# Encoder layer on eight cores: convolution by phases, a shorter selection, 20 stored weight chunks, residual rows on SyncE's queue

### What does this kernel compute?

```python
h = layer_norm(x, emb_ln_g, emb_ln_b)
proj = h @ w_in                                # 384 q | 256 kv | 32 rope | 1024 conv
attn = mla_attention(proj[..., :672])          # 8 heads, bidirectional
a, g = proj[..., 672:1184], proj[..., 1184:]
c = a * sigmoid(g)
c = depthwise_conv(c, conv_w, width=31, centred) + conv_b     # 512 channels
c = silu(layer_norm(c, conv_ln_g, conv_ln_b))
h = layer_norm(ALPHA * h + concat(attn, c) @ w_o, ln1_g, ln1_b)
aff = softmax(h @ w_router)                    # 16 experts
gates, idx = top_k(aff.T, 256)                 # each expert picks 256 tokens
y = (silu(h[idx] @ w_gate) * (h[idx] @ w_up)) @ w_down * gates
out = layer_norm(ALPHA * h + scatter_add(y, idx), ln2_g, ln2_b)
```

### Which lines change?

Tokens are loaded, kept and stored in the order of their position modulo 4 (four phases of 512). For the convolution 32 channels of all four phases share the 128 partitions, so that one product with a 128x128 weight tile covers four source and four destination phases: 9 products for each of 16 groups of 32 channels. The gated projection is written to a staging tile and spread to this layout by 16 DMAs, and the normed result is spread back by 16 more. The convolution's norm is done once over all tokens; the first block of latents is computed ahead of the convolution. The selection writes its counts directly in bf16, computes the new candidates beside the threshold, moves the gate preparation into waiting time, and counts positions with sums of the mask. Chunks 28 and 46 are no longer converted. The residual rows are stored from SyncE.

```diff
-PRE = [c for c in range(11, E * NCH) if c % 5 in (1, 3)]
-NC0, NC2, NC3 = 8, 10, 17
+NPH = 4
+TPH = S // NPH
+NG = 16
+NSH = 9
+HW = TPH + 2 * (NSH // 2)
+PRE = [c for c in range(11, E * NCH) if c % 5 in (1, 3) and c not in (28, 46)]
+NC0, NC2, NC3 = 6, 8, 15
...
+        def spread(b):
+            e.wait_ge(dve_hcp, 4 * b + 4)
+            for q in range(4):
+                e.dma_start(out=hph[b * 32:(b + 1) * 32, q::4, NSH // 2:NSH // 2 + TPH], in_=hst[b % 2][q * 32:(q + 1) * 32, :, :]).then_inc(ld_hph[b % 2], 16)
+
+        e.wait_ge(dve_hb, NT - 3)
         e.dma_start(out=wq_f[:], in_=wqb_d.rearrange("(k p) f -> p k f", p=128)).then_inc(ld_w, 16)
...
+    def sp_s1(e):
+        for p in range(4):
+            e.wait_ge(act_silu, NG)
+            for q in range(4):
+                e.dma_start(out=convT[q * 32:(q + 1) * 32, :, p * TPH:(p + 1) * TPH], in_=ct2[p * 32:(p + 1) * 32, q::4, 0:TPH]).then_inc(ld_conv_t, 16)
...
     def pe_s1(e):
         gate(e, end_s0)
+        e.wait_ge(pool_c, 4)
+        e.wait_ge(ld_wl, 16)
+        for c in range(4):
+            pe_latent(e, 0, c)
+        pe_sumsq_q(e, 0)
+        pe_latent(e, 0, 4)
         e.wait_ge(pool_edge, 2)
...
-                for k in range(31):
-                    i_ = e.matmul(bank(i % 2), lhsT=Dg[:, m * 31 + k, :], rhs=hcp[:, m, b * 512 + k:b * 512 + k + 512], start=(k == 0), stop=(k == 30))
-                i_.then_inc(pe_conv, 1)
...
+        for i in range(2):
+            e.wait_ge(ld_hph[i], 128)
+        for g in range(NG):
+            if g >= 2:
+                e.wait_ge(act_yc, g - 1)
+            for j in range(NSH):
+                i_ = e.matmul(bank(g % 2), lhsT=Dg[g // 8][:, g % 8, j * NPH:(j + 1) * NPH, :].rearrange("p d c -> p (d c)"), rhs=hph[:, g, j:j + TPH], start=(j == 0), stop=(j == NSH - 1))
+            i_.then_inc(pe_conv, 1)
+            if g == 1:
+                pe_sumsq_k(e, 0)
...
-            e.wait_ge(pool_r, 2 * t + 2)
-            e.dma_start(out=macc[t * 128:(t + 1) * 128, :], in_=xs[t][:]).then_inc(store_sem(t), 16)
...
+    def sp_s5(e):
+        for t in range(NT):
+            e.wait_ge(pool_r, 2 * t + 2)
+            e.dma_start(out=macc[t * 128:(t + 1) * 128, :], in_=xs[t][:]).then_inc(store_sem(t), 16)
...
-                e.tensor_scalar(out=junk[j][:], in0=A8[:], scalar1=cand[:, j:j + 1], scalar2=None, op0=ALU.is_ge, op1=ALU.add, accum_out=cnt[:, j:j + 1]).then_inc(dve_tk, 1)
-            e.wait_ge(dve_tk, n + 3)
-            e.tensor_copy(out=cnt2[:], in_=cnt[:]).then_inc(dve_tk, 1)
+                e.tensor_scalar(out=junk[j][:], in0=A8[:], scalar1=cand[:, j:j + 1], scalar2=None, op0=ALU.is_ge, op1=ALU.add, accum_out=cnt2[:, j:j + 1]).then_inc(dve_tk, 1)
...
+            if i < NX:
+                e.scalar_tensor_tensor(out=cand[:], in0=nge[:].to_broadcast([128, 3]), scalar=step, in1=jthr[:], op0=ALU.mult, op1=ALU.add).then_inc(dve_tk, 1)
+                e.scalar_tensor_tensor(out=thr[:], in0=nge[:], scalar=step, in1=thr[:], op0=ALU.mult, op1=ALU.add).then_inc(dve_tk, 1)
...
-        for t in range(NT):
-            for t2_ in range(t + 1):
-                lhs = ustr[:] if t2_ == t else onesb[:]
-                i_ = e.matmul(bank(5)[:, t * 16:(t + 1) * 16], lhsT=lhs, rhs=mask_tok[:, t2_ * 16:(t2_ + 1) * 16], start=(t2_ == 0), stop=(t2_ == t))
+        e.matmul(bank(5)[:, 0:NT * E], lhsT=identb[:], rhs=mask_tok[:], start=True, stop=False, skip_group_check=True)
+        for k in range(1, NPH):
+            e.matmul(pos_ps[:, k:NPH, :, :], lhsT=identb[:], rhs=mtv[:, 0:NPH - k, :, :], start=False, stop=False, skip_group_check=True)
```

More of the change, by code:

```diff
@@ L74, in release, with view @@
             self.pending.append(self.live.pop(id(t)))
+    def view(self, name, shape, dtype, tiles, skip=0):
+        spans = sorted(self.live[id(t)] for t in tiles)
+        for (a0, a1), (b0, b1) in zip(spans, spans[1:]):
+            assert a1 == b0
+        nbytes = 2 if dtype == BF16 else 4
+        for d_ in shape[1:]:
+            nbytes *= d_
+        assert spans[0][0] + skip + nbytes <= spans[-1][1]
+        self.n += 1
+        return self.nc.alloc_sbuf_tensor_at("%s_%d" % (name, self.n), list(shape), dtype, offset=spans[0][0] + skip)
     def over(self, name, shape, dtype, tiles):
@@ L162, in bankb, with token_rows @@
         return psum_b[:, i * 1024:(i + 1) * 1024]
+    def token_rows(rows, t):
+        return rows[t // 4, (t % 4) * 128:(t % 4 + 1) * 128, :]
     def gate(e, ends):
@@ L203, in build @@
     sinT = ar.alloc("sinT", [128, S], F32)
-    cw = ar.alloc("cw", [128, 4 * 31], F32)
-    Dg = ar.alloc("Dg", [128, 4 * 31, 128], BF16)
-    hcp = ar.alloc("hcp", [128, 4, S + 30], BF16)
+    Dg = [ar.alloc("Dg", [128, NG // 2, NSH * NPH, 32], BF16) for _ in range(2)]
     hT = ar.alloc("hT", [128, 8, S], BF16)
+    hph = ar.alloc("hph", [128, NG, HW], BF16)
+    hst = [ar.alloc("hst", [128, 4, TPH], BF16) for _ in range(2)]
+    NR1 = 8
+    xta = [ar.alloc("xt", [128, D], F32) for _ in range(NR1)]
+    wq_f = ar.view("wq_f", [128, 3, 768], F32, xta[0:3])
+    wkv_f = ar.view("wkv_f", [128, 2, 1024], F32, xta[3:5])
+    NHB = 4
     sig = [ar.alloc("sig", [128, 512], F32) for _ in range(2)]
@@ L215, in build @@
     rsc = [ar.alloc("rsc", [128, 512], F32) for _ in range(2)]
-    NR1 = 8
-    NHB = 4
-    xta = [ar.alloc("xt", [128, D], F32) for _ in range(NR1)]
+    cw = ar.alloc("cw", [128, NG, NSH * NPH], F32)
     hb = [ar.alloc("hb", [128, D], BF16) for _ in range(NHB)]
@@ L250, in build @@
     pool_edge = sem("pool_edge")
+    ld_hph = [sem("ld_hph%d" % i) for i in range(2)]
     dve_dg = sem("dve_Dg")
@@ L303, in sp_s0 @@
         e.dma_start(out=ustr[:], in_=c_ustr_d).then_inc(ld_const, 16)
+        e.dma_start(out=ones32[:], in_=c_ones32_d).then_inc(ld_const, 16)
         e.dma_start(out=tp[:].rearrange("p t c -> p (t c)"), in_=c_tp_d).then_inc(ld_tk, 16)
         e.dma_start(out=gmat[:], in_=c_gmat_d).then_inc(ld_tk, 16)
+        for b in range(4):
+            spread(b)
     def pool_s0(e):
@@ L491, in build @@
-    ctmp = [ar.alloc("ctmp", [128, 512], F32) for _ in range(2)]
+    cqb = ar.alloc("cqb", [128, 3, 512], BF16, top=True)
+    ckvb = ar.alloc("ckvb", [128, 2, 512], BF16, top=True)
+    cqn = [ar.alloc("cqn", [128, 3, 512], BF16, top=True)]
+    ckvn = [ar.alloc("ckvn", [128, 2, 512], BF16, top=True)]
+    cqn.append(ar.alloc("cqn", [128, 3, 512], BF16, top=True))
+    ckvn.append(ar.alloc("ckvn", [128, 2, 512], BF16, top=True))
+    sqq = [ar.alloc("sqq", [128, 512], F32, top=True) for _ in range(3)]
@@ new lines, in build @@
+    sqa = ar.alloc("sqa", [128, 512], F32, top=True)
+    rq = ar.alloc("rq", [128, 512], F32, top=True)
+    rk = ar.alloc("rk", [128, 512], F32, top=True)
+    yc = [ar.alloc("yc", [128, NG // 2, TPH], F32), ar.view("yc", [128, NG // 2, TPH], F32, xta[0:4])]
+    NYQ = 4
+    ysq = [ar.view("ysq", [128, TPH], F32, [xta[4]], 2048 * i) for i in range(2)]
+    ysq += [ar.view("ysq", [128, TPH], F32, [cqn[1], ckvn[1]], 2048 * i) for i in range(2)]
+    ysum = ar.view("ysum", [128, TPH], F32, hst, 0)
@@ L493, in build @@
+    qsum = ar.view("qsum", [128, TPH], F32, hst, 2048)
+    cmean = ar.view("cmean", [128, TPH], F32, hst, 4096)
+    cm2 = ar.view("cm2", [128, TPH], F32, hst, 6144)
+    crstd = rk
+    convT = ar.over("convT", [128, 4, S], BF16, [Dg[1]])
+    ct2 = ar.over("ct2", [128, NG, HW], BF16, [Dg[0]])
     pe_conv = sem("pe_conv")
-    act_ysq = sem("act_ysq")
+    act_yc = sem("act_yc")
     pe_stat = sem("pe_stat")
@@ L501, in build, with ych @@
     dve_sub = sem("dve_csub")
+    cv_mul = sem("dve_cmul")
     pool_cm = sem("pool_cmul")
-    dve_cm = sem("dve_cmul")
     act_silu = sem("act_convT")
+    ld_conv_t = sem("ld_convT")
+    pe_pj = sem("pe_latent")
+    pe_ss = sem("pe_sumsq")
+    act_sq = sem("act_sumsq")
+    act_rl = sem("act_rms_ln")
+    act_rq = sem("act_rq")
+    act_rk = sem("act_rk")
+    dve_ps = sem("dve_presum")
+    dve_cn = sem("dve_latent")
+    pe_v = sem("pe_v")
+    n_adds = 2 * (NG - 1)
+    def ych(g):
+        return yc[g // 8][:, g % 8, :]
@@ L506, in pool_s1, with lat_bank, on_pool, nth_mul @@
+    def lat_bank(n):
+        return bank(4 + n % 2) if n < 5 else bank(n % 2)
+    def on_pool(g):
+        return g % 3 == 1
+    def nth_mul(g):
+        return len([u for u in range(g + 1) if on_pool(u) == on_pool(g)])
+    def sp_s1(e):
[3 more added lines that the diff above has]
+                e.dma_start(out=convT[q * 32:(q + 1) * 32, :, p * TPH:(p + 1) * TPH], in_=ct2[p * 32:(p + 1) * 32, q::4, 0:TPH]).then_inc(ld_conv_t, 16)
     def pool_s1(e):
@@ L507, in pool_s1 @@
         gate(e, end_s0)
[L508 to L512, removed]
+        for g in range(NG):
+            if on_pool(g):
+                e.wait_ge(dve_sub, g + 1)
+                e.wait_ge(act_crs, 1)
+                e.tensor_tensor(out=ych(g), in0=ych(g), in1=crstd[:], op=ALU.mult).then_inc(pool_cm, 1)
@@ new lines, in pe_latent, with pe_sumsq_q @@
```

(185 more changed lines are left out.)

375 lines of the change are left out of this document (142 added, 233 removed).

### What did one profiled run look like?

How to read it: one execution, slowest core, us unless ns; L and a number is a source line. 1 busy time by engine, 2 the same in 40 slices (tenths; PEclk the granted TensorE clock), 3 DMA queues, 4 the chain that set the end, 5 groups by cost and what they waited for, 6 DMA issues and landing times.

```text
span 1993.0 us, 32455 instructions; the slowest of 8 cores (1971.7 to 1993.0 us)
## 1 busy us (share of the span) xinstructions
PE 1556.5 (78%) x12294; PEld 1055.7 (53%) x12470; DVE 629.5 (32%) x1488; ACT 707.1 (35%) x1051; POOL 243.1 (12%) x258
## 2 busy tenths in 40 slices
PE   3999788668777886199859799698889969879950
PEld 2444333345554443177737577576767757657730
DVE  7543367413223664611101121112111211111118
ACT  2613456679996453022202111121212212112216
POOL 0201100201001565001001101010010110001000
PEclk8999989889999998599979899899999989989985
DMA  8899999999996999899999999999999999999947
GB/s 196 164 110 110 113 111 112 158 160 132 110 113 127 137 132 174 166 141 166 200 195 205 197 198 211 222 194 201 207 198 228 197 196 207 211 211 183 234 106 296
DMA packets 49639, 345.15 MB, mean 173 GB/s; under 512 B 7104, under 2 KB 8512, under 8 KB 27472
## 3 DMA queue, kind: packets, MB, share of 16 engines
q0 software_dynamic: 31440, 242.64, 80.9%
q1 hardware_dynamic: 18048, 100.43, 15.4%
HBM read 514.29 MB, written 102.76 MB: 310 GB/s over the span
## 4 chain that ended last, share of the span: by engine, by line
PE 58%; ACT 14%; issue 9%; DVE 9%; another core or an unknown queue 5%; DMA 3%; POOL 1%; DVEq 0%; ACTq 0%; SPq 0%; POOLq 0%
PE ps L1559 11%; PE ps L1561 11%; PE ps L1540 11%; PE ps L1576 10%; ACT ptb L1066 9%; PE ps L535 4%; DMA moe_acc<-yg,idxi 3%; PE ps L1234 1%; PE ps L461 1%; PE ps L463 1%; PE ps L1251 1%; PE ps L1030 1%; DVE junk L1442 1%; PE ps L726 1%
## 5 line engine op out<-in xcount | busy, mean ns | idle before, releaser
L1644 DVE TENSOR_TENSOR actT<-ps,sa 128x256 bf16<-128x256 f32 x256 | 108.8, 425 | 867.5 <-ACT sa L1604 851.3
L1559 PE MATMUL ps<-xgT,wgu 128*128 128x256 bf16 x2048 | 273.7, 278 | 111.7 <-DMA wgu<-w_gu 94.2
L1604 ACT ACTIVATE sa<-ps 128x256 f32<-128x256 f32 x256 | 98.1, 383 | 674.8 <-PE ps L1561 674.7
L1559 PEld LDWEIGHTS ps<-xgT,wgu 128*128 128x128 bf16 x2048 | 201.9, 100 | 191.2 <-issue 125.3
L1561 PE MATMUL ps<-xgT,wgu 128*128 128x256 bf16 x2048 | 273.9, 278 | 0.0
L1576 PE MATMUL ps<-wdb,actT 128*128 128x512 bf16 x929 | 245.5, 386 | 18.2 <-DMA wdb<-w_down 10.9
L1066 ACT ACTIVATE ptb<-ps 128x1536 bf16<-128x1536 f32 x171 | 230.9, 1522 | 26.6 <-PE ps L1030 26.5
L1540 PE MATMUL ps<-Pm,h1b 128*128 128x256 bf16 x2048 | 228.9, 274 | 0.0
L1561 PEld LDWEIGHTS ps<-xgT,wgu 128*128 128x128 bf16 x2048 | 204.4, 100 | 27.3
L1540 PEld LDWEIGHTS ps<-Pm,h1b 128*128 128x128 bf16 x2048 | 201.7, 99 | 27.7
L1030 PE MATMUL ps<-qT,kT 128*128 128x512 bf16 x469 | 132.9, 388 | 53.6 <-ACT ptb L1066 35.1
(11 more groups left out here) (237 smaller groups left out, 1506.7 us busy)
## 6 DMA issues: line engine op xcount, KB each, us to landing
wgu<-w_gu POOLq DMA_DIRECT2D x42, 2048.0 KB, 54.9
w_gu_bf<-w_gu POOLq DMA_DIRECT2D x22, 2048.0 KB, 85.7
wgu<-w_gu_bf SPq DMA_DIRECT2D x22, 2048.0 KB, 22.8
wdb<-w_down POOLq DMA_DIRECT2D x42, 1024.0 KB, 60.7
w_down_bf<-w_down POOLq DMA_DIRECT2D x22, 1024.0 KB, 97.5
wdb<-w_down_bf SPq DMA_DIRECT2D x22, 1024.0 KB, 32.1
xt<-x SPq DMA_DIRECT2D x16, 512.0 KB, 7.8
xs<-x POOLq DMA_DIRECT2D x16, 512.0 KB, 26.0
```

Of the source, the lines that this page charges most:

```text
L1559: e.matmul(gb[:, 0:CAP], lhsT=wgu[s][:, 0, k, j * 128:(j + 1) * 128], rhs=xgT[:, k, :], start=(k == 0), stop=(k == 7))
L1604: e.activation(out=sa[ft % 2][:], in_=bank(4 + ft % 2)[:, 0:CAP], func=AF.Silu).then_inc(act_sa, 1)
L1644: e.tensor_tensor(out=actT[n % 4][:], in0=bank(4 + ft % 2)[:, CAP:2 * CAP], in1=sa[ft % 2][:], op=ALU.mult).then_inc(dve_at, 1)
```

### What were the times without the change?

| | |
|---|---|
| time, median of 3 runs | 2010.83 us (2005.85 to 2018.15) |
| the profiled execution's own time | 1994.09 us |
| its span on the slowest core | 1993.0 us |
| TensorE busy in the span | 1556.5 us (78%) |
| VectorE, ScalarE, Pool busy | 629.5, 707.1, 243.1 us |
| Pool's DMA queue (q0, software) | 242.64 MB, its packets took 80.9% of 16 engines' span |
| SyncE's DMA queue (q1, hardware) | 100.43 MB, 15.4% |
| HBM read and written | 514.29 MB and 102.76 MB |
| stages by TensorE's lines | s0 to 108, s1 to 256, s2 to 362, s3 to 626, s5 to 788, s6 to 843, s7 to 1924, end 1993 us |

### What happened to the run time?

The kernel now needs 4.4% more time.

The changed kernel takes 2102.91 us (median of 4 runs, 2092.71 to 2125.43), the kernel before 2009.03 us beside it: a ratio of 1.0443, 95% interval 1.0371 to 1.0514. It is slower by 4.4%. In the changed kernel's run of 2125.43 us, and in the profiled execution of experiment 5, four of the eight cores ran at a lower granted clock (0.77 and 0.80) than the rest, so the ratio leaves that run out and that profile is read on one of the other four. The kernels of the experiments ran on other occasions, on which the median of the kernel before was between 1991 and 2017 us, so they are compared by their ratio to it.

The account below looks back on a forecast made before the run. It took TensorE to bound the convolution stage and transfers the expert stage. 83 us saved ahead of the experts less 23 us more there gave 60 us less, from 2011 to 1950 us, range 1915 to 1985.

Parts of the forecast that it names:

- 77 us off the convolution's products: Convolution: 496 products fall to 144, 352 x 0.22 = about 77 us off TensorE, all of it on the path.
- 5 us for spreading the phases by DMA and for the late normalisation: Convolution: 5 us charged for the phase spreads and a normalisation that starts only after the last group.
- The part ahead of the experts ends 83 us sooner: Everything before the expert stage: convolution and selection savings less the charge for spreading, about 83 us sooner.
- About 11 us off the selection: Selection: 14 rounds lose a cast and a dependent update, 136 position products become 17; about 11 us.
- Two fp32 chunks cost 23 us in the expert stage, and two conversions fewer free 56 us ahead of it: Weight transfers: fp32 loads take 21 us instead of 9.6 each, 23 us more; two conversions of 28 us go earlier.
- The residual rows on SyncE's queue balance the rest of the backlog: Row stores: moving them to SyncE frees Pool's queue of 8 MB, taken to balance the remaining transfer backlog.
- The strongest way to no gain: Spreads and later weight loads queue behind conversions, the front's shortening returns as weight waits: about 2010 us; within 1% given 0.08.

Follow-up runs that it names:

- experiment 5: The changed kernel with no conversion in flight beside a spread, but two of the conversions held back for that issued earlier; ratio 0.9957 to the kernel before.

### Why was the prediction wrong?

**The main cause.** The change puts two spreads of 2 MB each on SyncE's queue, in 1 KB pieces, on the path of TensorE, at times when Pool's queue converts weights through the same 16 DMA engines. The engines took packets of the two queues in turn, one for one (1062 of each from 126 to 230 us), and a packet of the conversions is twelve times as long. So the convolution, whose products fell from 107.7 to 33.9 us, first waited 93.2 us, and the step behind it another 35.9. With no conversion in flight beside a spread the convolution began at 139.5 us instead of 232, the spread back landed within 14 us instead of 67, and the time fell from 1.0443 of the kernel before to 1.0154: about two thirds of the loss. With the conversions' rows cut in half, at the same rate, the first wait fell to 35 us and the time to 1.0329. With four more conversions queued ahead it stayed at 92 us, the second grew to 124, and the time rose to 1.0687.

**Why less TensorE work did not show even without that.** The transfers bound more than the expert stage. The DMA engines were busy 1929 us before and 1927 after, so the 1950 us forecast left them about 23 us to stand still, where they had 64 before; in the changed kernel they stood still for 168. The waits held the stages back, Pool issues the next conversions only when a stage begins, and so nothing moved from 366 to 446 us. When the conversions were held off the spreads, attention began 57 us sooner than in the kernel before, but gave it back to loads that stood behind conversions in Pool's queue (37.5 us for the norms' gains and the router's weights, 48.2 us for rows of x), and the experts began at the same 847 us. Issuing two of those conversions earlier, into idle time, brought the ratio from 1.0154 to 0.9957, although attention began 13 us later; on the same core the idle time went from 111 to 70 us.

**Point by point.**

- *77 us off the convolution's products.* Right as a count: 74 us of TensorE's busy time went. It lay on the path as far as attention, which began 57 us sooner once the spreads ran clear of conversions: close to 74 less the 16.5 us that VectorE then waited for a staging buffer. It did not reach the end.
- *5 us for spreading the phases by DMA and for the late normalisation.* This is the step that failed. Its price was taken without looking at what else was on the DMA engines then, though the trace of the kernel before showed them full of conversions at 112 GB/s from 108 to 216 us. The wait for the spread alone cost 93 us, the wait for the spread back 36 us of TensorE. VectorE's wait for a staging buffer came before them, 14 us; that one is not the turns, as it was 16.5 us with no conversion in flight. Its cause was not tested; SyncE issues the first spread at 88 us, behind 13 starts of other loads.
- *The part ahead of the experts ends 83 us sooner.* It ended 59 us later, at 907.7 in place of 848.4 us.
- *About 11 us off the selection.* It became 9 us shorter, and 6 of them went into waiting for the last stored row.
- *Two fp32 chunks cost 23 us in the expert stage, and two conversions fewer free 56 us ahead of it.* The prices are near. The 6.6 us a MB of Pool's queue is a mixture, 9.0 where it converts and 6.0 among the experts, so 28 us and 19 us a chunk, not 28 and 21; the expert stage took 28 us longer with the conversions held off the spreads and 42 in the changed kernel. But the time freed did not come off: with the two chunks alone changed on the kernel before, about 37 us of transfers went, the DMA engines fell from full to 0.31 from 843 to 900 us, where the last conversion had run, and the time fell by 0.3% (0.9954 to 0.9983). For the whole time the two chunks are no loss.
- *The residual rows on SyncE's queue balance the rest of the backlog.* The change of queue makes no difference: 1.0436 with Pool's queue storing them, 1.0443 with SyncE's.
- *The strongest way to no gain* named the spreads queueing behind conversions, and priced it at 2010 us, as if it could only eat up the gain. The spreads do not queue behind conversions: the first wait was 92 us with ten of them ahead as with six. They take turns with them, and cost what the turns cost, whatever was gained.

The Trainium skill states in "DMA: Bandwidth & Descriptors", section "Queues, rings and completion order", that each DMA engine goes round the queues that it has work for and changes only at the end of a packet. The trace agrees: 532 packets of SyncE's queue against 531 of Pool's in 54 us. The same page, in "SWDGE vs HWDGE vs iDMA", puts a packet at preferably no more than 4096 bytes. The measurement differs for these conversions, 5.96 MB in 531 packets or 11 KB each, and 5.4 KB with half the row, and it decides.

What stays open: whether the gain of the convolution can reach the end at all in this kernel. The best variant that was run, conversions held off the spreads and two of them issued earlier, took 0.9957 (0.991 to 1.0003) and is not clear of the kernel before.

### What carries over to other kernels?

Before a transfer is put on the path of a computing engine, look at what the DMA engines do at that time, on every queue: beside a stream of long packets a transfer in short pieces cost here its number of pieces per DMA engine times the time of the other queue's packet (about 102 us reckoned and 106.6 measured, 47 and 47.6 with half as long packets). And where the DMA engines are busy almost throughout, add up their busy and idle time first; in this kernel work taken off TensorE, or bytes taken off a queue, gained only as far as other transfers then started sooner.

### What did the runs show of the hardware?

- Two queues on the same DMA engines shared turns one for one while both were at work, with either size of packet: 994 against 990 packets with 5.4 KB (126 to 172 us), 1062 against 1062 with 11 KB (126 to 230 us).
- The length of a conversion's rows did not change its rate: 5.97 MB in 54 us with half rows, 5.96 with whole ones. Shorter rows let the other queue through at no cost that shows.
- In one profile of the kernel before, Pool's queue took 9.0 us for each MB that it converted from DRAM to DRAM and 6.0 for each MB where it loaded weights into SBUF.
- 2.1 MB in 1 KB pieces moved within SBUF in 14 us when nothing else ran, and in 67 to 156 us beside conversions, when the start of a single 128 KB transfer held SyncE for up to 40 us.
